# Backward recurrent units: the level keys move from VectorE to GpSimd

**Profiler page.** The page is one execution under the profiler, slowest core; times in us unless marked ns, Lnnn a source line. Parts: engine busy times, 40 slices in busy tenths (PEclk is TensorE's granted clock), DMA queues, the critical chain, the costliest instruction groups (busy, mean ns, idle before and its releaser), DMA issues.

```text
span 1575.7 us, 22101 instructions
## 1 busy us (share of the span) xinstructions
PE 1418.3 (90%) x8430; PEld 822.5 (52%) x8430; DVE 660.8 (42%) x1235; ACT 456.1 (29%) x772; POOL 322.3 (20%) x291
## 2 busy tenths in 40 slices
PE   5999999888899989999879999898789997999993
PEld 4556566666655623333355656666675553333332
DVE  1251137686412523433265312566771244433334
ACT  3323126523101412222142311562221042322223
POOL 5000019743000101110100000693330001101002
PEclk9999999999999899999969999999899997999997
DMA  8921110136043899984272111005142227999416
GB/s 241 326 58 54 54 57 2 49 115 139 2 134 98 308 394 359 353 311 139 93 275 54 54 54 54 31 1 162 32 109 81 75 113 309 396 383 356 158 41 220
DMA packets 125598, 245.91 MB, mean 156 GB/s; under 512 B 23776, under 2 KB 98072, under 8 KB 112952
## 3 DMA queue, kind: packets, MB, share of 16 engines
q1 hardware_dynamic: 106352, 187.49, 35.1%
q0 software_dynamic: 9088, 29.92, 5.6%
q10 hardware_dynamic: 10056, 27.09, 4.4%
HBM read 217.74 MB, written 26.74 MB: 155 GB/s over the span
## 4 chain that ended last, share of the span: by engine, by line
PE 76%; DVE 9%; ACT 4%; DMA 4%; POOL 3%; issue 3%; ACTq 0%; SPq 0%; DVEq 0%; POOLq 0%
PE ps L1567 24%; PE ps L2012 15%; PE ps L2071 7%; PE ps L1611 4%; PE ps L1683 3%; ACT scr L670 3%; PE ps L1822 3%; POOL scr L603 3%; PE ps L1997 2%; DMA wx<-in_w_up_dram 2%; PE ps L1882 2%; PE ps L1743 2%; DVE hT L1315 1%; PE ps L1706 1%; PE ps L1845 1%
## 5 line engine op out<-in xcount | busy, mean ns | idle before, releaser
L1567 PE MATMUL ps<-hT,ring 128*128 128x512 f32 x960 | 264.2, 437 | 8.4 <-ACT hT L670 7.0
L2012 PE MATMUL ps<-wx,hT 128*64 x544 | 252.1, 618 | 16.3 <-ACT wx L670 13.3
L2014 PE MATMUL ps<-wx,hT 128*64 128x512 f32 x544 | 252.1, 618 | 0.0
L1567 PEld LDWEIGHTS ps<-hT,ring 128*128 128x128 f32 x960 | 147.6, 193 | 127.5 <-issue 125.9
L2012 PEld LDWEIGHTS ps<-wx,hT 128*64 128x64 f32 x544 | 74.3, 142 | 165.4 <-issue 162.2
L644 POOL DMA_INDIRECT scr<-h_rows,slot_tok x28 | 39.9, 1424 | 488.5 <-DVE slot_tok L1445 270.6
L1567 PE MATMUL ps<-pT,ring 128*128 128x512 f32 (+1 forms) x512 | 138.8, 434 | 0.0
L603 POOL TENSOR_SCALAR scr<-scr,st 128x640 f32<-128x640 f32 (+1 forms) x80 | 128.7, 1627 | 43.5 <-DVE st L1188 43.3
L670 ACT ACTIVATE i_tok<-ps 128x256 f32<-128x256 f32 (+2 forms) x74 | 29.3, 396 | 331.3 <-PE ps L2014 241.0
L2072 PE MATMUL ps<-scr,i_tok 128*64 128x512 f32 x272 | 123.9, 598 | 0.0
L2071 PE MATMUL ps<-wx,i_tok 128*64 x272 | 123.9, 598 | 0.0
(11 more groups left out here) (254 smaller groups left out, 2096.6 us busy)
## 6 DMA issues: line engine op xcount, KB each, us to landing
ring<-in_w_ada_dram SPq DMA_DIRECT2D x45, 1024.0 KB, 5.3
wx<-in_w_gate_dram SPq DMA_DIRECT2D x32, 1024.0 KB, 6.7
wx<-in_w_up_dram SPq DMA_DIRECT2D x32, 1024.0 KB, 10.2
wx<-in_w_down_dram SPq DMA_DIRECT2D x32, 1024.0 KB, 9.6
y_rows<-scr ACTq DMA_DIRECT2D x34, 512.0 KB, 8.1
ring<-in_w_in_dram SPq DMA_DIRECT2D x14, 1024.0 KB, 9.2
c_dft_s<-const_dft_s_dram SPq DMA_DIRECT2D x2, 2048.0 KB, 14.3
ring<-in_w_in_dram SPq DMA_DIRECT2D x16, 256.0 KB, 4.6
```

What stands on the lines that cost most here:

```text
L1567: ins = mm(out[:, a:b], lhs, rhs[:, a:b], start=start, stop=stop, **kw)
L2012: mm(bank(2 + j)[0:TS, :].rearrange("p (w n) -> p w n", w=2), xk[:, j, k, 0:TS], w_a[:, :, k, :], start=(k == 0), stop=(k == KC - 1))
L2014: last = mm(bank(2 + j)[TS:P, :].rearrange("p (w n) -> p w n", w=2), xk[:, j, k, TS:P], copy_gu[:, :, k, :], start=(k == 0), stop=(k == KC ...
```

**Starting point.**

| | before |
|---|---|
| median of 3 runs | 1569.4 us (1569.13 to 1574.82) |
| profiled execution, its own time | 1577.63 us |
| its span | 1575.7 us |
| PE busy | 1418.3 us (90%) |
| DVE busy | 660.8 us (42%) |
| ACT busy | 456.1 us (29%) |
| POOL busy | 322.3 us (20%) |
| chain that ended last, by engine | PE 76%, DVE 9%, ACT 4%, DMA 4%, POOL 3%, issue 3% |

**Task.**

```python
def _chunk_gla(q, k, v, logf, s0):
    ...
    lower = jnp.tril(jnp.ones((CHUNK, CHUNK), dtype=bool))[:, :, None]

    def step(S, inp):
        qc, kc, vc, gc = inp
        b = jnp.cumsum(gc, axis=2)
        o_inter = jnp.einsum('bhtk,bhkv->bhtv', qc * jnp.exp(b), S)
        diff = b[:, :, :, None, :] - b[:, :, None, :, :]
        rel = jnp.where(lower, jnp.exp(jnp.minimum(diff, 0.0)), 0.0)
        a = jnp.einsum('bhtk,bhsk,bhtsk->bhts', qc, kc, rel)
        o_intra = jnp.einsum('bhts,bhsv->bhtv', a, vc)
        b_end = b[:, :, -1:, :]
        S = jnp.exp(b_end[:, :, 0, :])[..., None] * S + jnp.einsum('bhsk,bhsv->bhkv', kc * jnp.exp(b_end - b), vc)
        return S, o_inter + o_intra
    ...
o_f, s_f = _chunk_gla(qh, k_f, vh, logf_f, s_f0.astype(F32))
o_b, s_b = _chunk_gla(jnp.flip(qh, 1), jnp.flip(k_b, 1), jnp.flip(vh, 1), jnp.flip(logf_b, 1), s_b0.astype(F32))
```

**Change tried.** In backward units the product of keys and exponent moves from VectorE to GpSimd. GpSimd makes the differences of level i and then the keys of level i - 1; the last keys come after the sixth level. The keys count on a semaphore of their own, `lv_k`, which TensorE awaits beside the queries, and which GpSimd awaits before it overwrites an exponent. As an effect of the order, GpSimd's product for the diagonal (`scr[:, 4]`) now stands behind the keys of level 0. Forward units keep both products on VectorE. One more edit lets three late weight loads count on an existing semaphore instead of one of their own.

```diff
@@ -198,6 +198,16 @@
         eng.wait_ge(y_out[j], y_stores(l + 1, j, 0))
 
 
+def levels_ok(u, i):
+
+    return u // 2 * 18 + (12 + i + 1 if u % 2 else 2 * (i + 1))
+
+
+def keys_ok(u, i):
+
+    return u // 2 * 6 + i + 1
+
+
 def _proj_unit(u):
 
     i, j = IN_ORDER[u // 2], u % 2
...
@@ -324,7 +334,7 @@
         consts_in = sem("consts_in"); params_in = sem("params_in"); x_in = sem("x_in")
         late_in = sem("late_in"); dft_in = sem("dft_in"); lvl_ok = sem("lvl_ok")
         slot_in = [sem(f"slot_in{i}") for i in range(RING)]
-        ada_ps = sem("ada_ps"); ada_sb = sem("ada_sb"); ada_tr = sem("ada_tr"); late_ada = sem("late_ada")
+        ada_ps = sem("ada_ps"); ada_sb = sem("ada_sb"); ada_tr = sem("ada_tr")
         zero_done = sem("zero_done")
         xt_ps = sem("xt_ps"); xt_act = sem("xt_act"); xt_dve = sem("xt_dve")
         par_ps = sem("par_ps"); par_sb = sem("par_sb")
...
@@ -340,7 +350,7 @@
         sl_e = sem("sl_e"); sl_ok = sem("sl_ok")
         gt_in = sem("gt_in"); gt_e = sem("gt_e"); gt_den = sem("gt_den"); gt_ln = sem("gt_ln"); gt_ok = sem("gt_ok"); gt_d = sem("gt_d"); gt_k = sem("gt_k")
         dk_d = sem("dk_d"); dk_e = sem("dk_e"); dk_ok = sem("dk_ok")
-        lv_d = sem("lv_d"); lv_e = sem("lv_e"); lv_ok = sem("lv_ok")
+        lv_d = sem("lv_d"); lv_e = sem("lv_e"); lv_ok = sem("lv_ok"); lv_k = sem("lv_k")
         g_ps = sem("g_ps"); lone_ps = sem("lone_ps"); dg_in = sem("dg_in"); g_used = sem("g_used"); s_ok = sem("s_ok")
         inter_ps = sem("inter_ps"); intra_ps = sem("intra_ps")
         on_sq = sem("on_sq"); on_sum = sem("on_sum"); on_rs = sem("on_rs"); on_ln = sem("on_ln"); on_ok = sem("on_ok")
...
@@ -491,7 +501,7 @@
                 if l + 1 < DEPTH:
                     sp.wait_ge(dn_ps, gone[1])
                     for j in range(ADA_LATE):
-                        load_ada(late_slot(j), ADA * (l + 1) + ADA_IN - ADA_LATE + j, late_ada)
+                        load_ada(late_slot(j), ADA * (l + 1) + ADA_IN - ADA_LATE + j, consts_in)
                 landed_down(l, NE - 1)
 
                 sp.wait_ge(gu_ps, MT * (l + 1))
...
@@ -611,6 +621,18 @@
                             pool.wait_ge(pt_ps, 2 * (l * NPAIR + 17) + 2)
                             pool.wait_ge(pc_ps, samples(l, 17))
                         b = pT[:, C_HF + 2 * d + p, :]
+
+                        def level_keys(i):
+
+                            m, n = HALVES[i], u * 6 + i
+                            pool.wait_ge(lv_e, n + 1)
+                            pool.wait_ge(g_ps, (n - 2) // 6 * 9 + (n - 2) % 6 + 4)
+
+                            def halves(x):
+                                return x.rearrange("p (n m) -> p n m", m=2 * m)[:, :, m:2 * m]
+                            nc.gpsimd.tensor_tensor(halves(kk[:, i % 2, :]), halves(decayed[:, 2 * d + p, :]),
+                                                    halves(scr[:, 2 + i % 2, :]), ALU.mult).then_inc(lv_k, 1)
+
                         for i, m in enumerate(HALVES):
                             if i == 2:
 
...
@@ -623,7 +645,11 @@
                                                         ALU.mult).then_inc(dg_in, 1)
                             n = u * 6 + i
                             if n >= 2:
-                                pool.wait_ge(lv_ok, 2 * (n - 1))
+                                pool.wait_ge(lv_ok, levels_ok((n - 2) // 6, (n - 2) % 6))
+                            if d == 1 and i >= 2:
+                                pool.wait_ge(lv_k, keys_ok(u, i - 2))
+                            if d == 0 and i < 2 and u >= 1:
+                                pool.wait_ge(lv_k, keys_ok(u - 1, 4 + i))
                             bv = b.rearrange("p (n m) -> p n m", m=2 * m)
                             dv = scr[:, 2 + i % 2, :].rearrange("p (n m) -> p n m", m=2 * m)
                             nb = TOK // (2 * m)
...
@@ -635,6 +661,10 @@
                                 q, k = slice(0, m), slice(m, 2 * m)
                             nc.gpsimd.tensor_tensor(dv[:, :, q], bv[:, :, q], ref, ALU.subtract).then_inc(lv_d, 1)
                             nc.gpsimd.tensor_tensor(dv[:, :, k], ref, bv[:, :, k], ALU.subtract).then_inc(lv_d, 1)
+                            if d == 1 and i >= 1:
+                                level_keys(i - 1)
+                        if d == 1:
+                            level_keys(5)
                 pool.wait_ge(tb_ok, l + 1)
                 all_of(pool, hr_out, l, TT, 16)
                 def gather(j):
...
@@ -1264,7 +1294,8 @@
                             qs, ks = (slice(m, 2 * m), slice(0, m)) if d == 0 else (slice(0, m), slice(m, 2 * m))
                             e = scr[:, 2 + i % 2, :]
                             V.tensor_tensor(halves(scr[:, 6 + i % 2, :], qs), halves(q, qs), halves(e, qs), ALU.mult).then_inc(lv_ok, 1)
-                            V.tensor_tensor(halves(kk[:, i % 2, :], ks), halves(k, ks), halves(e, ks), ALU.mult).then_inc(lv_ok, 1)
+                            if d == 0:
+                                V.tensor_tensor(halves(kk[:, i % 2, :], ks), halves(k, ks), halves(e, ks), ALU.mult).then_inc(lv_ok, 1)
                         g0 = u * 9
                         level(0)
                         level(1)
...
@@ -1814,7 +1845,9 @@
                                     a0, a1 = HEAD_TILE[0, t], HEAD_TILE[1, t]
                                     last = mm(out[:, a0:a1 + 1:a1 - a0], scr[:, 4, t * P:(t + 1) * P], blockones[:, 0:P:64], start=True, stop=True)
                             else:
-                                pe.wait_ge(lv_ok, 2 * (u * 6 + i))
+                                pe.wait_ge(lv_ok, levels_ok(u, i - 1))
+                                if d == 1:
+                                    pe.wait_ge(lv_k, keys_ok(u, i - 1))
 
                                 def scores(h, t):
 
...
@@ -2092,7 +2125,7 @@
                 down_last()
                 if l + 1 < DEPTH:
                     pe.wait_ge(dn_sb, MT * (l + 1))
-                    pe.wait_ge(late_ada, 16 * ADA_LATE)
+                    pe.wait_ge(consts_in, 16 * (N_CONST + ADA_LATE))
                     for m in range(ADA_MID[l], ADA_MID[l] + ADA_LATE + 1):
                         if m < ADA_MID[l] + ADA_LATE:
                             mid_product(m)
```

**After the run.** About level: a run takes 0.42% more time than it did.

The changed kernel takes 1582.51 us (median of 20 runs, 1577.66 to 1592.6), the kernel before 1576.13 us in the median of 20 runs. The ratio is 1.0042, with a 95% interval of 1.0025 to 1.0059: slower by about 6.6 us, where 1.3 us less was forecast. The profiled execution took 1578.28 us.

What follows compares the result with a forecast made beforehand. The prediction took VectorE's masked copy, queries and keys to pace the middle levels of backward units. A gain of 2.9 us less 1.6 us contention gave 1.3 us, so 1568.1 us, between 1565.0 and 1573.0.

Steps and rivals of the forecast that it cites:

- What bounds the unit: In middle levels of a backward unit, VectorE's masked copy (0.86 us), queries (0.37) and keys (0.40) precede the scores.
- The relief of 0.7 us a unit: In levels 2, 3 and 4 of backward units, moving the keys starts scores 0.7 us earlier, 2.9 us in all.
- GpSimd keeps up: In middle levels a key product takes GpSimd about 0.78 us, a level about 2.3 us, just below VectorE's 2.5.
- The contention of 0.4 us a unit: At the decay products and queries of levels 3 and 4, overlaps take back 0.4 us a unit, 1.6 in all.
- The strongest way to the other side: Middle-level GpSimd operations all take 0.97 us, 2.9 a level against 2.5; units lose about 1.5 us, giving 1575.4 us.
- within half a per cent: Whole kernel's time within 0.5% of before: chance 0.90; faster by over 0.5%: 0.04; slower by over 0.5%: 0.06.

**Why the prediction was wrong.**

The main cause of the outcome is that VectorE's products with two inputs in SBUF and GpSimd's products slow each other when they run at the same time; TensorE then waits longer, and its granted clock was lower too. The change took 24 products of about 0.48 us off VectorE, 11.5 us, and VectorE's busy time in the four backward units stayed: 79.5 us before and 79.1 us after. With GpSimd's key products cut to a tenth of their columns and all else as in the change, it fell to 68.0 us. So the relief was real, and the contention gave all of it back. A backward unit at full clock went from 21.31 to 22.12 us.

**What bounds the unit: right.** The prediction said that VectorE's chain of masked copy, queries and keys sets the pace of the middle levels, and in the changed kernel the chain of waits still runs through VectorE's copies and queries.

**The relief of 0.7 us a unit: right in size.** With GpSimd's keys cut to a tenth a unit took 20.60 us against 21.31 us before, 0.71 us less, though parts of it ran at a lower clock; at the same granted clock of 0.92 the difference was 1.0 us (20.6 against 21.62 us). The prediction held the gain at 0.7 us, and not at the 1.2 us of three key products, because of GpSimd's own pace. That reason isn't tested by this run, in which a cut product took GpSimd only 0.25 us.

**GpSimd keeps up: nearly right.** A key product took 0.86 us alone, where the estimate was 0.78 us from half of the diagonal product. The chain of waits of the changed kernel runs from the queries to the scores and not through GpSimd's keys.

**The contention of 0.4 us a unit: the term that failed.** At full clock the changed unit took 22.12 us. That is 0.8 us more than before and 1.5 us more than with the keys cut to a tenth, so contention cost about 1.5 us a unit or more, and not 0.4. The prediction had seen one overlap before the change: GpSimd's difference took 0.97 us instead of 0.76, and VectorE's product 1.08 us instead of 0.48. It named three overlaps that would come, at the decay product and at the queries of levels 3 and 4. At the 0.6 us that VectorE lost in the one it had seen, these are 1.8 us, but it wrote 0.4 us without adding them up, and it didn't name the states. In the last backward unit the queries of level 3 and 4 stretched the chain by 0.6 and 0.8 us (from 0.37 us to 0.98 and 1.14), the decay product delayed TensorE's transposes by 0.2 us, and the product of the states ahead of the first masked copy added 0.5 us (0.83 us instead of 0.35). Together that is 2.1 us; less the 1.2 us of the three key products that left this chain, that leaves 0.9 us, against 0.8 us measured. In the first backward unit the decay product took 1.94 us instead of 0.84 and delayed the transposes by 0.6 us. The Trainium skill, SBUF — State Buffer, section "Who interferes with whom", says that a VectorE instruction with two SBUF inputs contends with a GpSimd instruction that reads SBUF, and that one with at most one SBUF input, outside VectorE's two-port modes, does not. This case's trace agrees on both: the two-input products doubled, and the masked copy from PSUM stayed at 0.85 us. Putting the diagonal product ahead of the keys again cured the decay product (0.85 us) and no more: 1588.3 us, no faster than the changed kernel.

**TensorE's clock: missing from the prediction.** Contention alone is four units of 0.8 us, 3.2 us. Over 65 runs of the kernel before and 32 of the changed one, a fit of time on mean granted clock gives 2.7 us (standard error 0.5) between the two at the same clock, and 1.14 us for each 0.001 of clock. The clock itself was 0.9624 before and 0.9574 after, which by that fit is 5.6 us more. Together 8.3 us, the difference of these means (1584.0 and 1575.7 us), so by this fit the clock is the larger share. The mean clock went the way of the contention: 0.964 with the keys cut to a tenth, 0.962 before, 0.957 after, and 0.942 when both engines made the keys. That idle time of TensorE in backward units moves it was tested: with short idle products in its waits there, the changed kernel went from 0.957 to 0.965 and from 1583.89 to 1579.75 us, although its units grew. The same products in the kernel before changed nothing measurable in the whole (1575.88 against 1576.22 us), but split its runs: eight of 12 had a mean clock of 0.967, and four had 0.954 to 0.957 and took 1588 to 1593 us. So that idle time bears on the clock is shown, and that the longer waits of the change account for all of the 5.6 us is not. Where in the kernel the lower clock bites isn't settled either: single profiles have it in backward units and also in the forward units behind them. The Trainium skill, TensorE: Matmul & The Clock Gate, says in "Part 1: The HAM clock gate" that the clock is set by how busy TensorE has recently been; the changed kernel with fillers agrees, and the four slow runs of the kernel before with fillers aren't explained by it. It also calls the effect variable from run to run, and the kernel before alone ranged from 0.952 to 0.972 in mean clock in one job.

**The strongest way to the other side, 1575.4 us: near in size, by luck.** The prediction's worst case had GpSimd set the pace at 2.9 us a level, the products at the start stretched too, and 1.5 us lost a unit, from 1569.4 us. Measured against the kernel before it, that is a loss of 6.0 us, close to the 6.6 us found, but its parts were others: 0.8 us a unit by contention, net of the relief, on VectorE's chain and not at GpSimd's pace, and the rest with the clock. A ratio of 1.0038 as this way gives, and 1.0042 as measured, both lie within half a per cent, where 0.90 was placed; the prediction gave the sign no chance of its own.

**The level of the range.** The range, 1565.0 to 1573.0 us, was built around three runs of the kernel before with a median of 1569.4 us; 20 runs of it gave 1576.13 us. That alone puts the measured time 6.7 us higher than the change explains. Moved up by as much, the range would end at 1579.7 us, still below the 1582.51 us measured, and the ratio shows that the sign was wrong.

The rival causes: that the hand-over between engines costs the time fell with the cut keys (same waits, 20.60 us a unit). That the three late weight loads, which the change makes count on another semaphore, cost it fell when the keys alone were moved (ratio 1.0076).

**What to carry to other kernels.**

Work moved from VectorE to GpSimd relieves VectorE fully only where it doesn't fall under VectorE's products with two inputs in SBUF; price each overlap at the longer duration, on both engines, before counting the gain. Where TensorE waits in short stretches, look at the granted clock before and after: a longer wait can cost more than its length in what follows. Compare kernels with many runs and the clock of each, since one profile of each showed equal spans here (1575.7 and 1575.9 us) for a loss of 0.4%.

**What the runs showed of the hardware.**

Idle products on TensorE can make a kernel faster: 5 products of zeros at four places in four units, 1.30 us each time, took 4.1 us off the changed kernel, with the mean granted clock up from 0.957 to 0.965. In the kernel before they gained nothing (1575.88 against 1576.22 us). A two-input VectorE product of 128x640 went from 0.84 to 1.94 us under a GpSimd product of 1.54 us, so by 1.10 us; one of 128x320 went from 0.48 to between 1.07 and 1.24 us. A pair of state products of 128x128 took 0.73 us with GpSimd idle, 1.09 us under its differences and 1.84 us under its key products. The masked copy of 128x640 out of PSUM took 0.85 us with or without GpSimd at work.
